# A hybrid encoder block: zero products on TensorE between the first pieces, alternating state updates, last tile in column parts

### Which function is being tuned?

```python
D_MODEL, SEQ, CHUNK, WINDOW = 1024, 2048, 64, 128
...
h = rmsnorm(x, g_pre)
proj = einsum('btd,de->bte', h, w_in)
(q_a, k_a, v_a, lr_a, z_a, q_b, k_b, v_b, z_b, m_a, m_b) = split_cols(proj)
...
def step(S, inp):                      # one chunk of 64 tokens
    q_, k_, v_, g_ = inp
    b = cumsum(g_, axis=1); b_last = b[:, -1]
    k_dec = k_ * exp(b_last[:, None] - b)
    S = S * exp(b_last)[..., None] + einsum('bchk,bchv->bhkv', k_dec, v_)
    return S, einsum('bchk,bhkv->bchv', q_, S)
...
o_a = rmsnorm(o_a, g_gla) * silu(z_a)
y_a = einsum('bte,ed->btd', o_a, w_branch_gla)
# branch b: rope(q_b), rope(k_b), scores over this and the preceding chunk,
# softmax with a sink, times v_b, times silu(z_b), then w_branch_swa
...
y = sigmoid(m_a + b_a) * y_a + sigmoid(m_b + b_b) * y_b
x = x + rmsnorm(einsum('btd,de->bte', y, w_out), g_post)
```

### Which lines change?

- The halo is only the last 64 tokens of the preceding tile; the high parts stand in 64 columns of one stationary tile and the low parts in the other 64, so two matmuls do the work of three, and VectorE copies and adds the two halves of the result.
- TensorE multiplies zeros (25 matmuls of 512 columns) before its first data, and zeros of 256 columns between the pieces of the halo's product and three times after it.
- The first own tile is loaded and split in two parts. The halves 1 and 2 are passed from ScalarE to VectorE to TensorE in pieces, as half 0 was; half 3 and the later ones are passed whole, as before.
- `UP` 0 and 1 are issued together, and 2 and 3: the matmuls alternate between the chunks (stationary and moving rows 0 to 63 and 64 to 127) and their banks.
- The last tile of the last job is made in two column parts of 256 in two banks, and its sum of squares in two parts.

```diff
-plan("out", 1, banks=(P0, P1))
+plan("out", 1, banks=(P0, P1, K0))
...
+NWARM = 25
+
+NPIECED = 3
...
-        halo = token_tile("halo", pre_t_at, pre_t_at + 4 * K1)
+        halo_raw = tile("halo_raw", [P, KT, CH], f32, pre_t_at)
+        halo = tile("halo", [P, KT, P], f32r, pre_t_at + 4 * K1)
...
+        OWN_PARTS = [(0, slice(0, KH)), (0, slice(KH, KT)), (1, slice(0, KT))]
+
+        def pieces_before(n):
+
+            return 0 if n == 0 else KT + (n - 1) * KH
...
-            go(halo[0][:, :, :], xt[0], own_in[0])
+            go(halo_raw[:, :, :], xh, halo_in)
...
-            for t in range(NT):
-                go(own[t][0][:, :, :], xt[1 + t], own_in[1 + t])
+            for n, (t, k) in enumerate(OWN_PARTS):
+                go(own[t][0][:, k, :], xt[1 + t, :, k, :], own_in[n])
             load_half(1)
             load_half(2)
             load_half(3)
-            for t in range(NT + 1):
+            go(x_stat[0][CH:P, :], xn[0, CH:P, :], stat_in[0])
+            for t in range(1, NT + 1):
...
-                    order = [(half, t) for t in range(NT) for half in range(2)]
+                    order = [(half, t) for t in range(NT - 1) for half in range(2)]
                 for step
...
-                    pe.wait_ge(w_lo_ok, n)
+                    if n >= NPIECED:
+                        pe.wait_ge(w_lo_ok, n - NPIECED + 1)
                     dst = take(job, banks[t]) if half == 0 else bank[banks[t]]
                     for k in range(KH):
                         kt = half * KH + k
+                        if n < NPIECED and t == 0:
+                            pe.wait_ge(first_lo_ok, pieces_before(n) + k + 1)
...
+                if job == PLAN[-1][0]:
+                    last_tile(job, toks[NT - 1])
+
+            def last_tile(job, toks):
+
+                for c in range(2):
+                    b = BANKS[job][NT - 1 + c]
+                    dst = take(job, b)
+                    cols_ = slice(c * W // 2, (c + 1) * W // 2)
+                    for kt in range(KT):
+                        r = SLOT[chunk_halves(job)[kt // KH]]
+                        ins = three(dst[:, 0:W // 2], [part[:, kt, :] for part in toks],
+                                    (w_hi[r][:, kt % KH, cols_], w_lo[r][:, kt % KH, cols_]), kt == 0, kt == KT - 1)
+                    ins.then_inc(full[b], 1)
...
+            def keep_warm(n, width):
+
+                for _ in range(n):
+                    ins = mm(bank[D0][:, 0:width], junk[:, 0:P], junk[:, 0:width])
+                return ins
+
             def key_values(job):
 
-                for t, (b, c0_) in enumerate(((P0, 0), (P0, 2 * P), (P1, 0))):
-                    pe.wait_ge(own_lo_ok[t], 1)
+                pe.wait_ge(warm_ok, 1)
+                keep_warm(NWARM, W)
+                pe.wait_ge(halo_lo_ok, 1)
+                dst = take(job, P0)
+                for kt in range(KT):
+                    if kt:
+                        keep_warm(5 if kt == KH else 1, W // 2)
+                    pe.wait_ge(first_lo_ok, kt + 1)
+                    mm(dst[:, 0:2 * P], halo[:, kt, :], piece(w_hi, 0, kt), kt == 0, False)
+                    mm(dst[:, 0:2 * P], halo[:, kt, :], piece(w_lo, 0, kt), False, kt == KT - 1)
+                keep_warm(3, W // 2).then_inc(warm_read, 1)
+                for t, (b, c0_) in enumerate(((P0, 2 * P), (P1, 0))):
                     dst = take(job, b)
-                    toks = (halo, own[0], own[1])[t]
                     for kt in range(KT):
-                        if t == 0:
-                            pe.wait_ge(first_lo_ok, kt + 1)
-                        ins = three(dst[:, c0_:c0_ + 2 * P], (toks[1][:, kt, :], toks[2][:, kt, :]),
+                        if (t, kt % KH) in ((0, 0), (1, 0)):
+                            pe.wait_ge(own_lo_ok, 1 + kt // KH if t == 0 else len(OWN_PARTS))
+                        ins = three(dst[:, c0_:c0_ + 2 * P], (own[t][1][:, kt, :], own[t][2][:, kt, :]),
                                     (piece(w_hi, 0, kt), piece(w_lo, 0, kt)), kt == 0, kt == KT - 1)
-                    if t:
-                        ins.then_inc(full[b], 1)
+                    ins.then_inc(full[b], 1)
...
-                c = job[1]
-                t, toks = c // 2, slice(c % 2 * CH, (c % 2 + 1) * CH)
+                t = job[1] // 2
                 for j in range(2):
                     for b in BANKS["vA", j][:NT]:
                         wait_taken(pe, ("vA", j), b)
                 pe.wait_ge(kd_ok, NT)
-                for o, b in enumerate(BANKS[job]):
-                    dst = take(job, b)
+                for o in range(2):
+                    both = [(BANKS["UP", 2 * t + c][o], take(("UP", 2 * t + c), BANKS["UP", 2 * t + c][o]))
+                            for c in range(2)]
                     for h in (2 * o, 2 * o + 1):
-                        ins = mm(dst[:, h % 2 * DV:(h % 2 + 1) * DV], kd_own[t][toks, h * DK:(h + 1) * DK],
-                                 v_own[t][toks, h * DV:(h + 1) * DV])
-                    ins.then_inc(full[b], 1)
+                        for c, (b, dst) in enumerate(both):
+                            toks = slice(c * CH, (c + 1) * CH)
+                            ins = mm(dst[:, h % 2 * DV:(h % 2 + 1) * DV], kd_own[t][toks, h * DK:(h + 1) * DK],
+                                     v_own[t][toks, h * DV:(h + 1) * DV])
+                            if h % 2:
+                                ins.then_inc(full[b], 1)
...
+                elif kind == "UP" and job[1] % 2 == 0:
...
+                    act.wait_ge(warm_read, 1)
                     for t in range(NT + 1):
                         act.wait_ge(stat_in[t], 16)
-                        squares(x_stat[t][:, :], t)
+                        toks = slice(0 if t else CH, P)
+                        if t == 0:
+                            act.wait_ge(no_sum_ok, 1)
+                        squares(x_stat[t][toks, :], t, toks)
...
+                        if j and t == NT - 1:
+                            A(junk[:, W:W + W // 2], bank[banks[t]][:, 0:W // 2], ACT.Square,
+                              accum_out=third_sum[:, :]).then_inc(third_sum_ok, 1)
+                            wait_full(act, job, banks[NT])
+                            A(junk[:, W + W // 2:2 * W], bank[banks[NT]][:, 0:W // 2], ACT.Square,
+                              accum_out=esum[:, t, j:j + 1]).then_inc(esq_ok, 1)
+                        else:
...
+            V.memset(junk[:, :], 0.0).then_inc(warm_ok, 1)
             V.memset(total[:, :], 0.0).then_inc(total_ok, 1)
-            split_own(0)
+            V.memset(ssum[:, 0:1], 0.0).then_inc(no_sum_ok, 1)
+            dve.wait_ge(halo_hi_ok, 1)
+            TT(halo[:, :, 0:CH], halo_raw[:, :, :], as_f32(halo[:, :, CH:P]), ALU.subtract).then_inc(halo_lo_ok, 1)
             dve.wait_ge(const_in, 32)
             split_half(0)
-            split_own(1)
-            split_own(2)
+            for n in range(len(OWN_PARTS)):
+                split_own(n)
...
+                        toks, kv = slice(0, P), bank[b][:, c:c + 2 * P]
+                        if t == 0:
+                            toks, kv = slice(CH, P), turn[1][CH:P, 0:2 * P]
+                            V.tensor_copy(kv, bank[b][0:CH, 0:2 * P]).then_inc(halo_sum_ok, 1)
+                            dve.wait_ge(halo_sum_ok, 1)
+                            TT(kv, kv, bank[b][CH:P, 0:2 * P], ALU.add).then_inc(halo_sum_ok, 1)
+                            dve.wait_ge(halo_sum_ok, 2)
+                        rotate(kv[:, 0:P], t, 2, turn[0][toks, t * P:(t + 1) * P], kvn[toks, t, 0:P], toks)
+                        ins = TS(kvn[toks, t, P:2 * P], kv[:, P:2 * P], rs[toks, t:t + 1], None, ALU.mult)
...
+                            for c, b in enumerate(banks[t:]):
+                                cols_ = slice(W + c * W // 2, W + (c + 1) * W // 2)
+                                if c == 0:
+                                    dve.wait_ge(third_sum_ok, 1)
+                                else:
+                                    dve.wait_ge(esq_ok, 2 * NT)
+                                TT(end_raw[t][:, cols_], bank[b][:, 0:W // 2], gpost[:, cols_], ALU.mult) \
+                                    .then_inc(empty[b], 1)
+                                if c == 0:
+                                    dve.wait_ge(first_mean_ok, NT)
+                                    STT(first_mean[:, t:t + 1], third_sum[:, :], 1.0 / D, first_mean[:, t:t + 1],
+                                        ALU.mult, ALU.add).then_inc(first_mean_ok, 1)
```

More of the change, by code:

```diff
@@ L263, in tile, with build @@
                                             offset=self.take(nbytes) if start is None else start)
-def build(nc, xt, xn, w, wd, wlr, pos, cols, rows, mats, out):
+def build(nc, xh, xt, xn, w, wd, wlr, pos, cols, rows, mats, out):
     f32, f32r, i32 = mybir.dt.float32, mybir.dt.float32r, mybir.dt.int32
@@ L400, in build @@
```

(63 more changed lines are left out.)

31 lines of the change are left out of this document (15 added, 16 removed).

### What did one profiled run look like?

One profiled execution on the slowest core, in us unless ns is written; L12 is line 12 of the kernel. 1 busy time (PEld: TensorE's weight loads), 2 busy tenths in 40 slices (PEclk: granted clock), 3 DMA queues, 4 the chain that ended last, 5 costly groups with the idle time before them and its releaser, 6 DMA issues. The chain is left out here.

```text
span 484.6 us, 6823 instructions; the slowest of 8 cores (480.3 to 484.6 us)
## 1 busy us (share of the span) xinstructions
PE 460.0 (95%) x2548; PEld 381.9 (79%) x2548; DVE 330.0 (68%) x588; ACT 261.9 (54%) x486; POOL 19.7 (4%) x39
## 2 busy tenths in 40 slices
PE   1799989989999999999999999999999999999995
PEld 1778868878887888888888888888888987788884
DVE  2599768877677777998888863452652458796743
ACT  3684769977555445645655533541654435445451
POOL 5800000000000000000000000000000000000020
PEclk9989999999999999999999999999999999999998
DMA  6976965396911441232112145322154244229502
GB/s 189 330 281 202 336 253 183 80 327 245 326 54 43 137 147 67 72 103 85 67 66 82 50 143 216 134 93 66 41 183 168 88 173 174 87 88 347 212 7 88
DMA packets 17169, 73.10 MB, mean 151 GB/s; under 512 B 2160, under 2 KB 2416, under 8 KB 12016
## 3 DMA queue, kind: packets, MB, share of 16 engines
q1 hardware_dynamic: 17136, 72.66, 43.9%
HBM read 71.60 MB, written 1.05 MB: 150 GB/s over the span
## 5 line engine op out<-in xcount | busy, mean ns | idle before, releaser
L1197 DVE SCALAR_TENSOR_TENSOR w_lo<-w_raw,col_s,w_hi 128x512 fp32r<-128x512 f32 (+1 forms) x128 | 85.6, 733 | 34.2 <-ACT w_hi L955 34.1
L640 PE MATMUL bank<-w_hi,own_hi 128*128 128x512 f32 (+1 forms) x240 | 94.1, 392 | 5.0 <-DVE w_lo L1197 3.1
L640 PE MATMUL bank<-w_lo,own_hi 128*128 128x512 f32 (+1 forms) x240 | 92.3, 385 | 0.0
L955 ACT ACTIVATE w_hi<-w_raw,col_s 128x512 fp32r<-128x512 f32 (+1 forms) x128 | 79.8, 704 | 23.0 <-DMA w_raw<-in_w 22.9
L640 PE MATMUL bank<-w_hi,own_lo 128*128 128x512 f32 (+1 forms) x240 | 90.2, 385 | 0.0
L640 PEld LDWEIGHTS bank<-w_hi,own_hi 128*128 128x128 f32 x240 | 45.5, 190 | 15.0 <-DVE w_lo L1197 5.1
L640 PEld LDWEIGHTS bank<-w_lo,own_hi 128*128 128x128 f32 x240 | 45.4, 189 | 9.0
L640 PEld LDWEIGHTS bank<-w_hi,own_lo 128*128 128x128 f32 x240 | 45.4, 190 | 8.3
L640 PE MATMUL bank<-w_hi,pre_t_hi 128*128 128x512 f32 x112 | 44.6, 398 | 0.0
L640 PE MATMUL bank<-w_lo,pre_t_hi 128*128 128x512 f32 x112 | 43.8, 391 | 0.0
L640 PE MATMUL bank<-kd_hi,row_hi 128*128 128x512 f32 x112 | 43.7, 390 | 0.0
(11 more groups left out here) (208 smaller groups left out, 815.7 us busy)
## 6 DMA issues: line engine op xcount, KB each, us to landing
w_raw<-in_w SPq DMA_DIRECT2D x40, 1024.0 KB, 6.1
pre_stat<-in_xn SPq DMA_DIRECT2D x14, 512.0 KB, 8.2
pre_t_raw<-in_xt SPq DMA_DIRECT2D x14, 512.0 KB, 3.3
row_raw<-in_xn SPq DMA_DIRECT2D x28, 256.0 KB, 2.6
x_stat<-in_xn SPq DMA_DIRECT2D x3, 512.0 KB, 20.7
w_raw<-in_w SPq DMA_DIRECT2D x2, 512.0 KB, 8.2
own_raw<-in_xt SPq DMA_DIRECT2D x2, 512.0 KB, 10.7
x_end<-in_xn SPq DMA_DIRECT2D x2, 512.0 KB, 8.1
```

The source lines that it names most:

```text
L640: return nc.tensor.matmul(dst, weights, moving, start=start, stop=stop)
L955: ins = A(piece(w_hi, n, k), piece(w_raw, n, k), ACT.Copy, scale=g)
L1197: ins = STT(piece(w_lo, n, k), piece(w_raw, n, k), g, as_f32(piece(w_hi, n, k)), ALU.mult, ALU.subtract)
```

### How fast was the old version?

| what | value |
|---|---|
| timed runs | 500.37 us median of 3 (488.54 to 501.35) |
| the profiled execution | 486.42 us; span of its slowest core, core 1, 484.6 us |
| spans of the 8 cores | 480.3 to 484.6 us, mean granted clock 0.990 to 1.000 |
| TensorE matmul busy | 460.0 us (95%) |
| VectorE, ScalarE, GpSimd busy | 330.0 (68%), 261.9 (54%), 19.7 us (4%) |
| core 1, 0 to 10 us | TensorE matmul busy 0.00 us, DMA share 0.63 |
| core 1, 24 to 26, 26 to 28 and 28 to 30 us | granted TensorE clock 0.62, 0.53, 1.00 |
| core 1, TensorE timeline: starts of the 512-column products from 28.12 to 31.79 us | 16 steps, 0.23 us each |
| core 1, 30 to 60 us | TensorE busy 30.00 us, VectorE 25.55 us, granted clock 1.00 |
| core 1, start of the last matmul, of the last norm's scaling, end | 478.74, 480.74, 484.6 us |

### Did it help?

The edit hardly moved the run time (+0.46%).

| | before | changed |
|---|---|---|
| ratio, changed to before, 95% interval | | 1.0046 [1.0031, 1.0062] |
| the same in a second session, on another chip | | 1.0051 [1.0033, 1.0069] |
| median there of the executions that the ratio uses, us | 486.79 | 488.94 |
| profiled execution, us | 486.4 | 490.82 |
| spans of the eight cores, us | 480.3 to 484.6 | 484.7 to 489.0 |

The changed kernel's median in the first session is 490.66 us (14 runs). In many executions of that session half of the chip's cores ran slower for reasons outside the kernel, so the ratio, which leaves those out, is the result and not the quotient of the medians. 0.46% of 487 us is 2.2 us. The range of 480 to 501 us held the time. The sum behind the forecast was a gain of half a microsecond (485.9 on the profiled 486.4 us), so it had the wrong sign.

A forecast was written before the change was run, and what follows sets the result against it. TensorE was taken to bound the kernel; on the profiled 486.4 us, +0.5 at the start and -1.0 from the updates (last tile zero) gave 485.9. With one timed run at 488.5, the forecast was 487 us, range 480 to 501.

The forecast's parts named there:

- The earlier projection turns into a gap: Start of the kernel: query projection begins at 20.1 us, 6.2 earlier, but the gain becomes a new 5 us gap.
- half 4 still begins 1.1 us earlier (42.7 to 41.6): Start, TensorE at weight half 4: needed at 42.7 before, ready from VectorE at 41.6, so 1.1 us of gain is left.
- VectorE 0.3 us later (0.7 forward by smaller loads, 1.0 back by the halo's halves): Start, VectorE: half 4's low parts end at 41.6 instead of 41.3; loads pull 0.7 us forward, halo's halves cost 1.0.
- Less to load: Start: smaller loads help the projection begin at 20.1 us and pull VectorE forward by some 0.7 us.
- The addition of the halo's halves costs 1.0 us of VectorE: Start, VectorE: adding the two halves of the halo's result costs 1.0 us, part of reaching 41.6.
- Slow products behind the gap cost 1.6 us: TensorE behind the new gap: slow products lose 1.6 us, as after the earlier 3.06 us wait; start ends 0.5 worse.
- The low clock through a whole half, 4.8 us: Slower case, behind the new gap: 24 products at 0.43 us add 4.8 us, giving 491 us; chance of slower 0.04.
- The updates: Two groups of state updates: 16 records take 2.96 us, same-width reads 1.95; first group gains 1.0 us, second nothing.
- The last tile: End of the kernel: shorter reads gain about 0.4 us, 48 narrow products cost 0.4 more; net zero.
- the two 0.4 us that were said to cancel: Last tile: about 0.4 us gained by shorter reads at the end against 0.4 us lost by 48 narrow products.

### Why the direction was wrong

The kernel became slower by 0.46% (2.2 us; 2.5 us in a second comparison, ratio 1.0051 [1.0033, 1.0069]). The main cause is that TensorE was sped up at the start, where VectorE sets the pace. TensorE's query projection begins 2.6 to 3.1 us earlier. It then stands 5.5 to 6.1 us (0.7 before) until VectorE has split weight half 4, the fourth 1 MB half that TensorE reads from there on. Of the products behind that gap 9 to 10 run at the lower of the clock's two levels, 1.2 instead of 2.4 GHz, which costs 2.0 us. The second part is that VectorE itself delivers half 4 some 2 us later than before. With the gap filled by 24 unused products and nothing else touched, the slow products vanished. What follows half 4 came 1.9 us earlier, and the time fell from 488.94 to 487.49 us (by the ratios, from 1.0051 to 1.0010, 2.0 us).

The marks close against the comparison in one session, by the mean of eight cores. At the first state updates the changed kernel is 3.3 us later than before (400.23 against 396.89). At the second reads of the state, behind the updates, it is 2.4 us later (418.82 against 416.41), and the ratio says 2.5. With the gap filled the second reads are 0.6 us later (416.97), and the ratio, 1.0010 [0.9982, 1.0038], says 0.5. With half 4 split ahead of VectorE's key work (the norms, rotations and window copies of the keys) they are level (416.40), and the ratio was 1.0002 [0.9987, 1.0016]. That these agree to 0.1 us is partly luck, as each is one profiled execution.

Point by point:

- **The earlier projection turns into a gap: right.** A gap of 5 us was forecast, with half 4 at 41.6 us. On the core that the rows came from, half 4 begins at 41.75 behind a gap of 5.83:

```profile
41.75 0.80 PE L655 MATMUL bank<-w_hi,own_hi 128*128 128x512 f32 x1 [5.83 <-DVE w_lo L1258]
...
50.11 0.60 PE L763 MATMUL bank<-mat_raw,kw 128*128 128x128 f32 x4
```

  That the figure fits so well is luck. This core is the earliest of its eight, whose mean is 43.03, and in the changed kernel's other profile half 4 begins at 43.34 on the same core.

- **That half 4 still begins 1.1 us earlier (42.7 to 41.6): wrong, and this is the step that failed.** In the mean of eight cores it begins 1.6 to 2.1 us later (40.97 before, 42.59 and 43.03 in two profiles). This miss of 2.7 to 3.2 us is about the whole distance between the forecast gain of 0.5 us and the measured loss of 2.2 to 2.5 us. It has two parts, and the next point is the larger one. The smaller part, some 1 us, is the core that was read. That core had slow products in its first projection, so its TensorE reached half 4 at 42.66, 1.3 us after VectorE could deliver it. In the mean of the eight half 4 began only 0.4 us after VectorE could deliver it (40.97 against 40.6). Four cores had no slow products in the projection and waited 0.94 to 1.80 us for VectorE's half 4 before the change already. There an earlier TensorE gains nothing.

- **VectorE 0.3 us later (0.7 forward by smaller loads, 1.0 back by the halo's halves): wrong, by 1.7 to 2.1 us.** The last step of its key work, from whose start half 4 is ready in 4.25 us, began at 36.34 before and at 38.36 and 38.79 in the changed kernel, 2.0 to 2.4 us later. "Less to load" was taken to mean "loaded earlier". Half 3, on which VectorE's row of work hangs, began 1.0 us later (24.75 against 23.70). The statistics tile that the change cut to 64 tokens now loads into half of the partitions, beside half 3. With that load made whole again, half 3 began at 23.76 and the last step of the key work at 37.38. By the Trainium skill, page "DMA: Bandwidth & Descriptors", section "Rules for kernel authors", maximum bandwidth wants 128 partitions and at least 1 MiB in one transfer. The trace agrees in direction: from 22 to 24 us the mean of eight cores was 233 GB/s with the half tile and 306 with the whole one.

- **The addition of the halo's halves costs 1.0 us of VectorE: right**, it measured 0.91 (0.42 for the copy, 0.43 for the addition, and the joints). This and the late half 3 add up to the 2.0 us.

- **Slow products behind the gap cost 1.6 us: right mechanism, a size too small.** In the mean half 4 takes 7.6 us instead of 5.6, so 2.0 us, and filling the gap brought what follows 1.9 us forward. The number of slow products differed from core to core, 6 to 14, which is why one core's 1.6 was a sample and no constant. On the core that the rows came from half 4 took 8.4 us, 2.9 more than before. The windows of the slowest core show the clock (columns: stretch, length, busy time of TensorE, its weight loads, VectorE, ScalarE, GpSimd, granted clock, DMA share, GB/s):

```profile
36.00:43.00 7.00, 0.36 (x2) 0.00 (x0) 6.79 (x24) 5.12 (x8) 0.00 (x0) 0.71 0.98 304
43.00:46.00 3.00, 2.91 (x7) 2.33 (x8) 3.00 (x6) 1.15 (x2) 0.00 (x0) 0.50 0.98 343
46.00:48.00 2.00, 2.00 (x7) 1.52 (x6) 1.97 (x5) 1.66 (x4) 0.00 (x0) 0.50 0.47 197
48.00:50.00 2.00, 2.00 (x8) 1.58 (x7) 1.97 (x5) 1.89 (x6) 0.00 (x0) 0.70 0.01 4
50.00:52.00 2.00, 2.00 (x13) 1.67 (x12) 2.00 (x4) 1.80 (x3) 0.00 (x0) 1.00 0.00 0
```

  TensorE does next to nothing in the first window, the clock in the next two is 0.50, and it is back at 1.00 from 50 us. VectorE is busy throughout, so the wait is for its work and not for data. The Trainium skill, page "TensorE: Matmul & The Clock Gate", Part 1 on the clock gate, says of the start of a kernel that the same kernel measures 6, 11 or 14 cold matmuls in different runs. Here the gap lies in mid-kernel and the spread, 6 to 14, is between the cores of one execution; the trace agrees with the size of it.

- **The low clock through a whole half, 4.8 us: did not happen.** No core had more than 14 slow products of 24. The 491 us given for it counts the low clock twice: 4.8 us in place of the 1.6 already in the sum gives 489.1.

- **The updates: right.** The group of 16 went from 2.96 to 2.00 us. The first group gained 1.0; the second gained nothing, its wait for VectorE's state growing from 0.22 to 1.2. In the mean of eight cores 0.9 us came back there. With these updates alone in the kernel before, the groups measured the same 2.00 us, and the spans of four cores fell by 1.1 us, give or take 1.0. By the Trainium skill, page "TensorEngine Tiling (Array Packing)", section "Key Properties", different tiles of the array can execute in parallel; the trace agrees, with 16 products of the same size 0.96 us shorter for the order alone.

- **The last tile: zero, and the marks agree.** From the second reads of the state to the end it was 66.2 us before and 66.3 and 66.2 in the changed kernel. No run isolates the last tile, and none shows the two 0.4 us that were said to cancel.

- **The products of zeros** were given no term of their own. Taken out, they changed nothing that could be measured: 489.57 and 489.08 us against 488.94.

What stays open: how much of the 2.0 us by which VectorE's key work is late the half tile costs at the end. Its 1.0 us is shown up to half 4, in one profile, and not in a kernel time. Between the two profiles of the changed kernel the marks differ by 0.4 to 1.1 us, so single marks are good to about that.

### What carries over to other kernels?

Before valuing an earlier start of one engine, look on every core, not on the slowest alone, for the next place where it waits for another engine: a core that waits there already gains nothing, and the slowest core of a profile may be slow for just the reason that the change removes. When an early start ends in a gap of several microseconds, price the gap's low clock too (2.0 us here), or move work so that the limiting engine delivers sooner; splitting weight half 4 ahead of VectorE's key work gave back 2.2 to 2.4 us, which is about the whole loss. Cutting a load to 64 of 128 partitions isn't the same as making it cheap: look at when the load beside it lands.

### What did the hardware show that was not expected?

- With a load of 256 KB into 64 partitions beside a weight half of 1 MB, the DMA engines moved 233 GB/s in the mean of eight cores from 22 to 24 us, and 306 with the same tile loaded whole over 128 partitions. The busy share did not show it: on one core it was 0.97 at 203 GB/s and 0.94 at 305. With 256 KB more to move, the weight half began 1.0 us sooner.
- Slow products followed on all eight cores behind the changed kernel's gap (3.2 to 6.7 us over both profiles), and on none of the four behind the 0.94 to 1.80 us gaps of the kernel before. With half 4 split early, gaps of 1.4 to 2.3 us were followed by slow products on one core of eight, the one with 1.84. Without the zeros, gaps of 3.1 to 6.4 us were followed by slow products on all eight. So one gap doesn't have one price.
- Without any product of zeros (7.2 us of them ahead of the first data on one core) the projection began only 0.3 to 0.8 us later (20.70 in the mean, against 20.39 and 19.91 in the two profiles with them).
- One chip granted 0.81 of the clock for long stretches, also where TensorE never paused (14.00 us busy of 14.00 at 0.83). Three kernels with the changed start had it on all eight cores from about 24 to 34 us. The kernel before with only its updates changed had it there on four cores, while core 3 stood at 1.00. No profile of the kernel before was taken on that chip, so it stays open whether the changed start brings such a stretch on there; on the chip of the second comparison no profile has one.
